# Later places for small work in a decoder trunk: query and index transposes, the joined maps of differential attention, its factor from plain products, and attention steps placed ahead of top eights

**Trace summary.** The page is one execution under the profiler, slowest core; times in us unless marked ns, Lnnn a source line. Parts: engine busy times, 40 slices in busy tenths (PEclk is TensorE's granted clock), DMA queues, the critical chain, the costliest instruction groups (busy, mean ns, idle before and its releaser), DMA issues. The chain is left out here.

```text
span 1476.2 us, 18384 instructions
## 1 busy us (share of the span) xinstructions
PE 1352.4 (92%) x6872; PEld 1143.2 (77%) x6872; DVE 780.3 (53%) x1729; ACT 625.8 (42%) x1250; POOL 481.7 (33%) x193
## 2 busy tenths in 40 slices
PE   5889989999977899999998899899998779999995
PEld 5867778888866797888887678788887668888884
DVE  5557656543246765433375766654423676643145
ACT  4345334444244455433245443344434444644232
POOL 3322242332332233233443223323234222432443
PEclk8799999999999999999999999999999899999998
DMA  6312232231331133232313113222224111422221
GB/s 245 89 57 58 72 104 70 59 88 47 93 89 42 31 85 99 82 100 89 125 38 99 52 50 103 79 72 78 64 58 121 48 35 30 125 71 83 82 86 57
DMA packets 146839, 116.43 MB, mean 79 GB/s; under 512 B 5440, under 2 KB 131776, under 8 KB 146496
## 3 DMA queue, kind: packets, MB, share of 16 engines
q1 hardware_dynamic: 146608, 114.22, 27.3%
q10 hardware_dynamic: 144, 1.05, 0.2%
HBM read 112.10 MB, written 3.15 MB: 78 GB/s over the span
## 5 line engine op out<-in xcount | busy, mean ns | idle before, releaser
L648 POOL TENSOR_TENSOR weights_rest<-raw_weights,weights_head 128x1280 fp32r<-128x1280 f32 (+4 forms) x178 | 459.2, 2581 | 934.4 <-ACT weights_head L925 934.4
L663 PE MATMUL product<-weights_head,stationary_head 128*128 128x512 f32 (+3 forms) x768 | 295.9, 385 | 4.0 <-issue 4.0
L925 ACT ACTIVATE weights_head<-raw_weights 128x1280 fp32r<-128x1280 f32 (+4 forms) x178 | 198.1, 1115 | 220.2 <-PE product L665 165.2
L665 PE MATMUL product<-weights_head,stationary_rest 128*128 128x512 f32 (+3 forms) x768 | 288.7, 376 | 0.0
L664 PE MATMUL product<-weights_rest,stationary_head 128*128 128x512 f32 (+3 forms) x768 | 288.6, 376 | 0.0
L663 PE MATMUL product<-stationary_head,weights_head 128*128 128x512 f32 x640 | 265.4, 415 | 0.0
L665 PE MATMUL product<-stationary_head,weights_rest 128*128 128x512 f32 x640 | 252.8, 395 | 0.0
L664 PE MATMUL product<-stationary_rest,weights_head 128*128 128x512 f32 x640 | 252.7, 395 | 0.0
L1031 ACT ACTIVATE probabilities<-probabilities,negated_maxima 128x256 f32<-128x256 f32 (+3 forms) x160 | 86.5, 541 | 210.0 <-DVE negated_maxima L1315 209.3
L663 PEld LDWEIGHTS product<-weights_head,stationary_head 128*128 128x128 f32 x768 | 147.9, 193 | 25.7 <-issue 5.0
L665 PEld LDWEIGHTS product<-weights_head,stationary_rest 128*128 128x128 f32 x768 | 147.6, 192 | 24.3
(11 more groups left out here) (202 smaller groups left out, 1855.3 us busy)
## 6 DMA issues: line engine op xcount, KB each, us to landing
raw_weights<-in_w_in_dram SPq DMA_DIRECT2D x104, 512.0 KB, 3.8
raw_weights<-in_w_in_dram SPq DMA_DIRECT2D x72, 256.0 KB, 3.0
raw_weights<-in_w_branch_dram SPq DMA_DIRECT2D x80, 128.0 KB, 4.0
raw_weights<-in_w_out_dram SPq DMA_DIRECT2D x16, 512.0 KB, 3.7
merged<-in_w_mem_kv_dram SPq DMA_DIRECT2D x4, 1024.0 KB, 9.0
raw_weights<-in_w_in_dram SPq DMA_DIRECT2D x8, 416.0 KB, 3.3
raw_weights<-in_w_in_dram SPq DMA_DIRECT2D x8, 296.0 KB, 4.1
residual<-in_x_dram SPq DMA_DIRECT2D x4, 512.0 KB, 12.4
```

Source lines behind the costliest of these rows:

```text
L648: nc.gpsimd.tensor_tensor(WL[:, sw, 0:n], RAW[:, sr, 0:n], WH[:, sw, 0:n].bitcast(F32), ALU.subtract).then_inc(lo_done.sem, lo_done.step(i ...
L663: nc.tensor.matmul(dst, sh, mh, start=start, stop=False)
L665: return nc.tensor.matmul(dst, sl, mh, start=False, stop=stop)
L925: return nc.scalar.activation(dst, src, ACT.Copy, scale=scale)
```

**Timings so far.**

| | before |
|---|---|
| median of 3 runs, us | 1475.47 (1474.96 to 1480.24) |
| the profiled execution's own time, us | 1478.24 |
| its span, us | 1476.2 |
| TensorE matmuls busy, us | 1352.4 (92%) |
| TensorE weight loads busy, us | 1143.2 (77%) |
| VectorE busy, us | 780.3 (53%) |
| ScalarE busy, us | 625.8 (42%) |
| GpSimd busy, us | 481.7 (33%) |
| mean granted TensorE clock | 0.968 |

**Task.**

```python
D_MODEL, SEQ, DEPTH, N_MEM, N_HEADS, HEAD_DIM = 1024, 512, 2, 256, 4, 64
def hybrid_layer(...):                                  # called DEPTH times
    pr = split_projection(x @ w_in)
    o_a = dsa_attention(aq, ak, av, iq, ik, pr['i_w'])  # A: keys of the 128 best index scores
    o_b = moba_attention(bq, bk, bv)                    # B: causal, blocks
    pd = (p[:, :, 0] - lam * p[:, :, 1]).astype(v.dtype)   # C: two softmaxes, joined
    o_c = rms_norm(diff_attention(cq, ck, cv, lam), diff_norm) * (1.0 - lam_init)
    o_d = mla_attention(qn, qr, kn, kr, dv)             # D
    o_e = memory_attention(e_q, mk, mv)                 # E: 256 memory rows
    y = o * jax.nn.silu(z)
    u = jnp.einsum('btnc,ncd->btnd', y, w_branch)
    out = jnp.sum(jax.nn.sigmoid(g) * u, axis=2) @ w_out
    return layer_norm(DN_ALPHA * x + out, ln_g, ln_b)
```

**Modification.** The lists `att_steps` and `diff_steps` get empty slots behind the first transposes; in branch C, T and V of a unit come one slot later, at the head of the next round. Most rows of `PLACES` get other first and last groups and another order. The factor of branch C is made by a reciprocal and two `tensor_tensor` products in place of a reciprocal and one `scalar_tensor_tensor`.

```diff
@@ -97,7 +97,7 @@
 def att_steps(b):
 
 
-    out = [] if b == "E" else [[x] for j in range(2) for x in prep_steps(b, j)]
+    out = [] if b == "E" else [[x] for j in range(2) for x in prep_steps(b, j)] + [[]]
     for i in range(UNITS + LAG_V):
         out.append([("V", b, i - LAG_V)] if i >= LAG_V else [])
         if 0 <= i - LAG_T < UNITS:
@@ -111,48 +111,49 @@
 
 def diff_steps():
 
-    out = [[x] for j in range(2) for x in prep_steps("C", j)]
-    for i in range(UNITS + 5):
+    out = [[x] for j in range(2) for x in prep_steps("C", j)] + [[], []]
+    for i in range(UNITS + 3):
         first, second, third = [], [], []
+        if 0 <= i - 3 < UNITS:
+            first.append(("V", "C", i - 3))
+        if 0 <= i - 2 < UNITS:
+            first.append(("T", "C", i - 2))
         if i < UNITS:
             first.append(("S", "C", 2 * i))
             second.append(("S", "C", 2 * i + 1))
         if 0 <= i - 1 < UNITS:
             second.insert(0, ("W", i - 1))
-            third.append(("T", "C", i - 1))
-        if 0 <= i - 2 < UNITS:
-            third.insert(0, ("V", "C", i - 2))
         if i in (4, 8):
             third += prep_steps("C", 1 + i // 4)
         out += [first, second, third]
-    return [x for x in out if x]
+    return out
 
 
 
 
 
 PLACES = [
-    ("top of tile 1", ("A1", 0, 1), ("A0", 1, 1), 0.0),
-    ("index scores", ("E", 1, 0), ("A0", 1, 1), 0.0),
-    ("index transposes", ("IX", 3, 2), ("E", 1, 1), 0.0),
-    ("top of tile 2", ("A0", 2, 2), ("B1", 3, 3), 0.0),
     ("zero halves", ("A0", 3, 0), ("A0", 3, 0), 0.0),
-    ("E queries", ("E", 3, 3), ("A1", 0, 1), 0.0),
-    ("E attention", ("A1", 0, 2), ("A0", 3, 3), 0.0),
-    ("E out", ("B1", 0, 1), ("B1", 1, 1), 0.0),
-    ("top of tile 3", ("B0", 2, 1), ("gE1", 2, 3), 0.0),
-    ("B attention", ("gE0", 0, 0), ("gE1", 3, 2), 0.0),
+    ("index transposes", ("E", 0, 0), ("E", 1, 3), 0.0),
+    ("E queries", ("E", 3, 3), ("A1", 1, 2), 0.0),
+    ("E attention", ("A1", 1, 2), ("B1", 1, 0), 0.0),
+    ("index scores", ("E", 2, 0), ("A0", 1, 3), 0.0),
+    ("top of tile 1", ("A1", 0, 3), ("A0", 2, 0), 0.0),
+    ("top of tile 2", ("A0", 2, 1), ("B1", 3, 3), 0.0),
+    ("E out", ("B1", 1, 2), ("B1", 2, 1), 0.0),
+    ("B attention", ("gE0", 0, 4), ("gE1", 3, 3), 0.0),
+    ("top of tile 3", ("gE0", 0, 1), ("gE1", 2, 3), 0.0),
     ("B out", ("gE1", 3, 4), ("gB0", 0, 1), 0.0),
     ("norm gains", ("gB0", 1, 0), ("gB0", 1, 0), 0.0),
-    ("A attention", ("gB0", 0, 1), ("gB1", 3, 2), 0.0),
+    ("A attention", ("gB0", 0, 2), ("gB1", 3, 3), 0.0),
     ("A out", ("gB1", 3, 4), ("C0", 0, 3), 0.0),
     ("lambda", ("gB1", 3, 3), ("C0", 0, 2), 0.0),
-    ("C attention", ("gA0", 0, 0), ("D0", 2, 3), 0.0),
+    ("C attention", ("gA0", 0, 0), ("D0", 3, 1), 0.0),
     ("D norms", ("D0", 3, 1), ("D1", 0, 2), 0.0),
     ("roots and C norms", ("D1", 1, 0), ("D1", 2, 3), 0.0),
     ("D latents", ("D1", 1, 1), ("D1", 3, 1), 0.0),
     ("C out", ("gC0", 0, 0), ("gC0", 0, 2), 0.0),
-    ("D attention", ("gC0", 0, 1), ("gC1", 3, 2), 0.0),
+    ("D attention", ("gC0", 0, 2), ("gC1", 3, 3), 0.0),
     ("D out", ("gC1", 3, 4), ("gD0", 0, 1), 0.0),
 ]
 
@@ -1367,9 +1368,9 @@
                         rs = [RS[:, j % 2, 2 * t + m:2 * t + m + 1] for m in range(2)]
                         f = [CF[:, 2 * (i % 2) + m:2 * (i % 2) + m + 1] for m in range(2)]
                         dve.wait_ge(exped.sem, exped.at(L, ("C", 2 * i + 1)))
-                        chain(nc.vector.reciprocal(f[0], rs[1]))
-                        chain(nc.vector.scalar_tensor_tensor(out=f[1], in0=f[0], scalar=rs[0], in1=LAM[:, 4:5],
-                                                             op0=ALU.mult, op1=ALU.mult))
+                        chain(nc.vector.reciprocal(f[1], rs[1]))
+                        chain(nc.vector.tensor_tensor(f[0], f[1], rs[0], ALU.mult))
+                        chain(nc.vector.tensor_tensor(f[1], f[0], LAM[:, 4:5], ALU.mult))
                         nc.vector.scalar_tensor_tensor(out=first, in0=second, scalar=f[1], in1=first, op0=ALU.mult,
                                                        op1=ALU.add).then_inc(joined.sem, note(joined, step))
                     elif kind == "R":
```

**Outcome.** About level: a run takes 0.24% less time than it did.

The changed kernel takes 1473.07 us (median of 20 runs, 1469.28 to 1477.08), the kernel before 1476.32 us (20 runs, 1473.04 to 1480.24). The ratio is 0.9976, with a 95% interval of 0.9967 to 0.9986: faster by a quarter of a per cent, where 1448 us was forecast, and outside the range of 1434 to 1466 us.

What follows compares the result with a forecast made beforehand. TensorE was taken as the bound, busy 92% of the span with about 124 us idle between matmuls. Gains of 21, 4, 6 and 6 us against charges of 3 and 6 us: 1475.5 - 37 + 9 = about 1448 us, between 1434 and 1466.

Steps and rivals of the forecast that it cites:

- C's first scores wait 7.8 us for their operands: Branch C: first scores' 7.8 us wait for split operands gets two empty slots; among three waits totalling 25 us, 21 back.
- C's transposes get another slot behind the joining: Branch C: transposes wait 9.1 us and more for the joined maps; another slot between brings 6 us back.
- E's attention goes ahead of a top eight: C and E: scores wait 36.1 us for row maxima; E's attention step moves ahead, C's order stays; 6 us back.
- The factor in plain products gives nothing: Branch C's factor on VectorE: plain products show the same spread as the one-element instruction, so the stall stays; no gain.
- costs 3 us for the added instruction: VectorE, branch C's factor: one more instruction of some 0.2 us in 32 units, about 6 us, charged at 3 us.
- B's first transpose waits 10.4 us for the rotation: Branch B, behind B0's last tile: 10.4 us wait, moved four groups on; among three waits totalling 25 us, 21 back.
- E's second 7.1 us for the split: E's queries, second transpose: 7.1 us wait, row stretched from three groups to eight; among three waits totalling 25 us, 21 back.
- The 6 us set aside for new waits: Where E's attention now meets tile 2's top eights: a charge of 6 us for new waits.
- The index transposes' 5.8 us come back by 4: Index transposes: they wait 5.8 us and move two groups on; 4 us back.
- The strongest way to the other side: Whole kernel: VectorE stays late, 37 us shrink to 5, new waits cost 9: 1480 us; slower by over 0.5%: 0.04.

**Why the prediction was wrong.**

The forecast was 1448 us, the change measured 1473.07 us against 1476.32 us. The sign and the reason for a gain (idle time of TensorE) were right; the forecast gain of 28 us was more than eight times the measured one. **The main cause: the change of branch C, booked as a gain, costs 8.8 us; with C alone put back as before the kernel took 1464.27 us.** The other places win about 13 us (ratio 0.9912, 0.9895 to 0.9928), under half of the forecast net gain, so even without C the time would have been above the forecast 1448 us.

1. *C's first scores wait 7.8 us for their operands and get two empty slots, most of it comes back.* This step failed. The wait did shrink to 2.3 us, but in both kernels the first scores start 7.2 us behind the transposes; the empty slots only let TensorE do two more groups meanwhile. The next wait is for the first maximum, and VectorE does its work in the order of the list: it came behind the second head's split, now also behind a gate group's two sums (1.4 us) and a cast that took 2.87 us instead of 0.42 us beside GpSimd's subtraction. That wait grew from 2.89 to 6.79 us in layer 0. The two slots and the later last place, given to an otherwise unchanged C, took the kernel from 1464.27 to 1472.9 us: as much as the whole loss. All later rounds are shifted against the gate groups as well. In the kernel with these two parts alone C's end also meets D's norms (3.5 us of new waits over both layers); the changed kernel doesn't have this wait, but has 42.0 us of waits for maxima in C, where that one has 31.0 us and the kernel with all of C put back 19.6 us.
2. *C's transposes get another slot behind the joining, 6 us come back; E's attention goes ahead of a top eight, and the scores' waits for maxima shrink by 6 us, while C's order stays.* The first half came true as a row (12.7 us for both kinds of joined maps, now 3.9 us) and not as time: with C's transposes (T) and contexts (V) put back in their old slots, the two leading slots kept, the kernel took 1472.97 us. In E the waits for maxima did shrink by 6.0 us (10.4 to 4.4). But C's rose from 22.9 to 42.0 us and B's from nothing to 7.0 us, so that all of them rose from 36.1 to 53.4 us. The forecast put no cost on C's new order, as if its list were as dense after as before. Before, empty slots were filtered out: 53 slots over 52 groups of products, one or two groups between any two scores. After, they are kept: 62 slots over 54 groups, and two pairs of scores have no group between. With no leading slots and the old last place again, but the new order and crowding kept, the kernel took 1485.23 us, 21 us more than with all of C as before. Behind the two leading slots the same order and crowding cost nothing on balance (1473.07 against 1472.97 us).
3. *The factor in plain products gives nothing, and costs 3 us for the added instruction.* The first half was right: the first product takes up to 2672 ns, as the one instruction did (2707 ns), and its long forms end with GpSimd's subtraction. The charge was too high: two products take 160 ns each where one instruction took 219 ns, and with the old factor put back the kernel took 1472.84 us. The Trainium skill, SBUF — State Buffer, Who interferes with whom, says that a VectorE instruction with two SBUF inputs contends with a GpSimd instruction that reads SBUF, that casts can enter the two-port modes that contend with GpSimd, and that an instruction with at most one SBUF input outside those modes does not contend; the trace agrees: the first product goes from 159 to 2672 ns, the reciprocal stays at 153 to 165 ns, the cast goes from 418 to 2879 ns.
4. *B's first transpose waits 10.4 us for the rotation, E's second 7.1 us for the split; nearly all comes back.* Both waits went, the time in part: the stretch of the gates of E and B, which holds B's attention, became about 1 us shorter a layer, the stretch from the index projection to B's (IX to B0), which holds E's attention, 4.2 and 3.9 us. New waits stand in place: B's scores wait 3.5 us a layer for maxima, contexts 2.8 us (0.4 before) and index scores 4.8 us (1.8 before) for ScalarE. The 6 us set aside for new waits were too few; over the whole kernel the waits named above lost 31.8 us (10.4, 7.1, 5.5 and 8.8) and others gained 28.0 us (17.3, 5.9 and 4.8). Most of what IX to B0 won is clock: in layer 0 idle time there fell by only 1.0 us (14.5 to 13.5), busy time by 3.2 us with the granted clock at 0.96 instead of 0.94; layer 1 shows the same.
5. *The index transposes' 5.8 us come back by 4.* They stayed at 5.7 us; the reason is open.
6. Not forecast: the stretch with D's attention, which got an empty slot and later places, became 2.0 us shorter in each layer.

The strongest way to the other side, that waits only move because VectorE stays late, was named and priced at 1480 us with a small chance; it is what happened in C. What stays open: how C's loss divides between the first maximum, the later rounds and the clock; the first scores' two waits together grew by only 1.2 us in layer 0 (6.8 to 8.0).

The clock makes part of it. In C's stretches TensorE's busy time for the same matmuls grew from 101.9 to 106.4 us (granted clock 0.93, then 0.90) and from 100.0 to 102.0 us (0.96, then 0.93), 6.5 us of the 10.9 us by which they became longer; against the kernel with C alone put back (102.2 and 102.5 us at 0.93) it is 3.7 of 12.6 us. Idle time alone doesn't account for the clock: 19.6 us of it went with 0.93, 21.5 us with 0.92 and 26.3 us with 0.87, but in the second layer of the kernel before 22.5 us went with 0.96.

**What to carry to other kernels.**

A wait that one producer ends need not be worth its length: look at the next thing that the same in-order engine must do for the waiting engine, and whether the filler work that hides the first wait puts its own follow-up work (here two sums and another engine's subtraction) ahead of it. Count how a new list of steps falls on the work it is spread over before pricing its places, empty slots included. Where several parts of a change act on one stretch, put each back alone and also apply each alone: here either part alone lost time, and their losses did not add.

**What the runs showed of the hardware.**

A VectorE multiply of one element per partition takes 160 ns, and up to 2.7 us when both inputs are in SBUF and GpSimd runs a subtraction of 128x1280; it ends with that subtraction (one multiply ran from 448.81 to 451.48 us, the subtraction from 448.52 to 451.46 us). In the same trace a cast from SBUF to SBUF goes from 418 to 2879 ns in the same way. The maxima that read scores in PSUM, and the reciprocals, don't show it. So where a cast of 0.42 us falls against another engine's work put the first maximum, and with it TensorE's next scores, off by some 2.5 us here, with no instruction of that part changed.
